# Routing of a mixture of experts: the six 1024-wide subtractions of a bf16 split on VectorE instead of GpSimd

## The diff under test

GpSimd's two loops over the subtractions are removed. VectorE gets the same six: the first subtraction of tile 0 after the residual of tile 1, that of tile 1 between the copies of the turned tiles 1 and 2, that of tile 2 between the two routing groups; the last subtractions of tiles 0 and 1 before the wait for the ranks, that of tile 2 behind `cum_ready`. GpSimd's wait for `parts_ready` 3 stays where it was.

```diff
--- before.py
+++ after.py
@@ -1192,17 +1192,6 @@
                             ("pt_done", 1), ("pool_pw", 3), ("csel_used", 1), ("chunks_used", CHUNKS)):
                 pool.sem_inc(S(name), n)
 
-            def first_rest(i):
-                n = TILES[i][1]
-                pool.wait_ge(S("hi_ready"), i + 1)
-                nc.gpsimd.tensor_tensor(rest[0:n, i, :], xm[i][0:n, :], parts[0:n, 0, i, :], ALU.subtract).then_inc(S("rest"), 1)
-
-            first_rest(0)
-            for i, (t0, n) in enumerate(TILES):
-                if i < 2:
-                    first_rest(i + 1)
-                pool.wait_ge(S("mid_ready"), i + 1)
-                nc.gpsimd.tensor_tensor(parts[0:n, 2, i, :], rest[0:n, i, :], parts[0:n, 1, i, :], ALU.subtract).then_inc(S("parts_ready"), 1)
             pool.wait_ge(S("parts_ready"), 3)
             pool.wait_ge(S("group_used"), 28)
 
@@ -1538,12 +1527,24 @@
                 v.tensor_tensor(x, x, bank(j)[0:n, 0:256], ALU.add).then_inc(S(f"pj_free{j % 2}"), 1)
                 dve.wait_ge(S(f"pj_free{j % 2}"), j // 2 + 1)
 
+            def first_rest(i):
+                n = TILES[i][1]
+                dve.wait_ge(S("hi_ready"), i + 1)
+                v.tensor_tensor(rest[0:n, i, :], xm[i][0:n, :], parts[0:n, 0, i, :], ALU.subtract).then_inc(S("rest"), 1)
+
+            def last_rest(i):
+                n = TILES[i][1]
+                dve.wait_ge(S("mid_ready"), i + 1)
+                v.tensor_tensor(parts[0:n, 2, i, :], rest[0:n, i, :], parts[0:n, 1, i, :], ALU.subtract).then_inc(S("parts_ready"), 1)
+
             for gg in range(3):
                 for i in range(3):
                     residual(gg, i)
             for i, (t0, n) in enumerate(TILES):
                 residual(3, i)
                 dve.sem_inc(S("x1_ready"), 1)
+                if i == 1:
+                    first_rest(0)
                 if i == 2:
                     turned_rows(0)
                 inv = inverse_rms(i, n, 1)
@@ -1552,6 +1553,7 @@
                 v.scalar_tensor_tensor(out=xm[i][0:n, :], in0=acc[0:n, i, :], scalar=inv, in1=nmb[0:n, :],
                                        op0=ALU.mult, op1=ALU.mult).then_inc(S("xm_ready"), 1)
             turned_rows(1)
+            first_rest(1)
             turned_rows(2)
 
             exps = cst[:, C_EXP:C_EXP + NE]
@@ -1563,6 +1565,8 @@
                 return [n] + [x[0:n] for x in top[i]]
 
             for group in ((0,), (1, 2)):
+                if group == (1, 2):
+                    first_rest(2)
                 for i in group:
                     n, lg, t8, i8, f8 = of(i)
                     dve.wait_ge(S("logits"), i + 1)
@@ -1595,6 +1599,8 @@
                     n, lg, t8, i8, f8 = of(i)
                     v.tensor_scalar(f8[:, 8:9], t8[:, 0:1], -1.0, None, ALU.mult).then_inc(S("top_ready"), 1)
 
+            last_rest(0)
+            last_rest(1)
             dve.wait_ge(S("ranks"), 1)
             dve.wait_ge(S("zeros_set"), 2)
             for i, (t0, n) in enumerate(TILES):
@@ -1609,6 +1615,7 @@
             do(v.tensor_tensor_scan(cumf[:, 2, 1:], ones[0:1, 0:NE], cumf[:, (MAXB - 2) % 2, 1:], 0.0, ALU.mult, ALU.add))
             do(v.tensor_copy(cum[:, :], cumf[:, 2, :]))
             dve.sem_inc(S("cum_ready"), 1)
+            last_rest(2)
 
             for i, (t0, n) in enumerate(TILES):
                 lg, t8, i8, f8 = (x[0:n] for x in top[i])
```

## What the kernel has to compute

```python
logits = jnp.dot(x, w_router) + b_router          # x: 320 rows, normalised
top_val, top_idx = lax.top_k(logits, 4)
gates = jax.nn.softmax(top_val, axis=-1)
# rows go to their experts, in blocks
gu = jnp.dot(xb, w_gate_up[e]) + b_gate_up[e]
g = jnp.minimum(gu[:, :D_FF], 7.0)
up = jnp.clip(gu[:, D_FF:], -7.0, 7.0)
hdn = (up + 1.0) * (g * jax.nn.sigmoid(1.702 * g))
out = jnp.dot(hdn, w_down[e]) + b_down[e]
y = sum over the 4 chosen experts of gate * out
```

## Baseline

| what | us |
|---|---|
| median of three runs (range) | 1308.88 (1308.01 to 1310.18) |
| profiled execution: time, span | 1307.82, 1306.1 |
| TensorE busy in the span | 1247.9 (96%) |
| VectorE busy | 467.4 (36%) |
| GpSimd busy | 255.1 (20%) |
| last mixer matmuls end; rank matmuls | 331.3; 349.92 to 352.41 |
| GpSimd clears `pt` | at 346.25, 0.37 long |
| GpSimd enters the expert loop; first gather | 354.07; 358.02 to 362.03 |
| first expert matmul | 363.16 |

### Profiler output for the unedited kernel

How to read it: one execution, slowest core, us unless ns; L and a number is a source line. 1 busy time by engine, 2 the same in 40 slices (tenths; PEclk the granted TensorE clock), 3 DMA queues, 4 the chain that set the end, 5 groups by cost and what they waited for, 6 DMA issues and landing times.

```text
span 1306.1 us, 22600 instructions
## 1 busy us (share of the span) xinstructions
PE 1247.9 (96%) x7932; PEld 566.5 (43%) x7933; DVE 467.4 (36%) x931; ACT 168.2 (13%) x299; POOL 255.1 (20%) x444
## 2 busy tenths in 40 slices
PE   7999999999599999999999999999999999999995
PEld 4666666667443333343333334333333343333332
DVE  5758757231732222232222223222222232222224
ACT  3651015102300000000000000000000000000002
POOL 1067760000421111112111111111111112111100
PEclk9999999999699999999999999999999999999998
DMA  8323331497379999999999999999999999999994
GB/s 223 97 65 97 97 97 65 132 319 302 146 295 417 421 421 423 422 422 422 422 422 422 422 422 422 422 422 422 422 422 422 422 422 423 422 422 422 423 422 182
DMA packets 97120, 440.89 MB, mean 338 GB/s; under 512 B 16100, under 2 KB 45312, under 8 KB 47936
## 3 DMA queue, kind: packets, MB, share of 16 engines
q1 hardware_dynamic: 94720, 439.31, 83.5%
q10 hardware_dynamic: 2368, 1.15, 0.3%
HBM read 437.97 MB, written 1.87 MB: 337 GB/s over the span
## 4 chain that ended last, share of the span: by engine, by line
PE 71%; SPq 10%; DVE 9%; DMA 4%; ACT 3%; issue 2%; POOL 0%; DVEq 0%; POOLq 0%; ACTq 0%
PE psum L828 27%; PE psum L866 14%; PE psum L491 13%; SPq L367 9%; PE psum L808 6%; DMA big<-in_w_gate_up_dram 4%; PE psum L747 3%; PE psum L469 2%; DVE m L1647 1%; DVE m L1650 1%; DVE m L1644 1%; PE psum L503 1%; ACT m L1114 1%; PE psum L590 1%; PE psum L838 1%
## 5 line engine op out<-in xcount | busy, mean ns | idle before, releaser
L828 PE MATMUL psum<-big,m 128*64 128x512 f32 x2048 | 474.0, 597 | 2.2 <-DVE m L1627 1.1
L1634 DVE TENSOR_TENSOR acc<-acc,psum 128x512 f32<-128x512 f32 (+1 forms) x198 | 126.9, 681 | 584.1 <-PE psum L808 584.1
L828 PEld LDWEIGHTS psum<-big,m 128*64 128x64 f32 x2048 | 137.4, 136 | 304.5 <-issue 277.0
L866 PE MATMUL psum<-big,m 128*64 128x512 f32 x1024 | 226.8, 595 | 0.0
L491 PE MATMUL psum<-big,m 128*128 128x320 f32 x576 | 167.3, 446 | 2.5 <-PE psum L491 0.9
L1232 POOL COPY m<-uT 96x64 bf16 x32 | 7.5, 234 | 675.7 <-PE psum L852 675.4
L491 PEld LDWEIGHTS psum<-big,m 128*128 128x128 f32 x576 | 109.6, 195 | 54.1 <-issue 13.6
L866 PEld LDWEIGHTS psum<-big,m 128*64 128x64 f32 x1024 | 71.3, 137 | 134.2 <-issue 129.5
L808 PE MATMUL psum<-m 64*128 64x512 f32 (+1 forms) x396 | 110.0, 632 | 3.9 <-DVE acc L1634 2.9
L1114 ACT ACTIVATE m<-m 128x512 f32<-128x512 f32 x32 | 20.2, 630 | 581.6 <-DVE m L1644 581.6
L794 PE MATMUL psum<-m 128*128 128x64 bf16 x2376 | 76.8, 195 | 5.6 <-POOLq L1228 5.6
(11 more groups left out here) (257 smaller groups left out, 818.1 us busy)
## 6 DMA issues: line engine op xcount, KB each, us to landing
big<-in_w_gate_up_dram SPq DMA_DIRECT2D x256, 1024.0 KB, 22.8
big<-in_w_down_dram SPq DMA_DIRECT2D x128, 1024.0 KB, 24.5
m<-in_w_in_dram SPq DMA_DIRECT2D x18, 1024.0 KB, 5.4
m<-in_w_s_glu_dram SPq DMA_DIRECT2D x8, 512.0 KB, 4.0
m<-in_w_out_dram SPq DMA_DIRECT2D x4, 1024.0 KB, 11.0
acc<-in_x_prompt_dram SPq DMA_DIRECT2D x4, 512.0 KB, 5.3
m<-in_w_ml_out_dram SPq DMA_DIRECT2D x2, 1024.0 KB, 5.0
out_dram<-acc SPq DMA_DIRECT2D x2, 512.0 KB, 2.6
```

Source lines behind the costliest of these rows:

```text
L828: mm = pe.matmul(psum[SLOT * hf:SLOT * hf + SLOT, GB + gu, :], xeT[:, c, :], big[:, base:base + 512], start=(c == 0), stop=(c == GU_CHUNKS ...
L866: mm = pe.matmul(psum[SLOT * hf:SLOT * hf + SLOT, DB, :], hT[:, m, half, :], big[:, base:base + 512], start=False, stop=(c == DN_CHUNKS - ...
L1634: v.tensor_tensor(x, x, psum[0:n, CB + hf, :], ALU.add).then_inc(S("added"), 1)
```

## Forecast, written ahead of the run

VectorE's serial chain binds from router to first expert matmul, then the weight stream. 7.0 us off, less 1.2, 1.2 and 0.2, puts the table 4.3 earlier; 2.6 kept from 1308.9 gives 1306.3 us, range 1304.3 to 1309.2.

## Timing with the edit

Run time stayed within half a per cent, down by 0.18%.

Over 20 runs of each the changed kernel took 1306.15 us (median, 1304.17 to 1307.97) and the kernel before 1307.95 us (1305.86 to 1310.18). The ratio is 0.9982, with a 95% interval of 0.9977 to 0.9988, so the gain is 2.4 us, between 1.6 and 3.0 (the two medians alone lie 1.8 apart): 0.18%, just short of 0.2%.

A forecast was written before the change was run, and what follows sets the result against it.

The forecast's parts named there:

- 7.0 us off VectorE's routing chain: Routing chain: with the six subtractions off GpSimd, the cast and masks on VectorE shrink from 8.0 to about 1.0 us.
- 1.22 us for each subtraction on VectorE: On VectorE: a 1024-wide subtraction estimated at 1.22 us, from 0.69 for a 512-wide subtract-like operation.
- 1.2 us in front of the first group, 1.2 in front of the second, 0.2 for the two under the rank matmuls: Routing: what VectorE pays for moved subtractions; the first hides in a wait; block table at 349.7 rather than 354.0, 4.3 earlier.
- GpSimd, which still waits for the last subtraction behind the table, keeps only 2.6 of it: Expert loop entry: last subtraction runs 349.75 to 350.97, then the clear; GpSimd off at 351.45, not 354.07: 2.6 of 4.3.
- The loads of the second expert stay where they are: Second expert's loads: the third first subtraction they wait for ends about 342.2 instead of 342.0; no change, idle queue time behind.
- After the first expert matmul the weight stream binds, and what starts the experts earlier is kept to the end: From the first expert matmul: TensorE waits between chunks for weights to land; an earlier expert start, 2.6 us, is kept.
- The way to slower: Gather and first 32 expert matmuls: TensorE's clock stays at 0.5, adding 7.2 us, 1313.5 us; slower by over 0.2% got 0.09.
- the worst case: Expert matmuls: low clock over the first 32, 7.2 us, doubles them; 1308.9 - 2.6 + 7.2 = 1313.5 us.

## Afterwards

### Why the prediction was right in sum, and where its terms were off

The main cause of the gain (1307.95 to 1306.15 us, ratio 0.9982) is that GpSimd's wide subtractions held up VectorE's small routing operations, and the change took them away. Before, a cast of 4 columns took 1.56 us and four 32-column masks 2.10 and 4.38 (for three); after, 0.17, 0.24 and 0.83. With the change in place and five subtractions added on GpSimd that nobody waits for, the masks took 1.95 and 5.88 us again and the kernel 1313.0 us, 4.6 us more than the kernel before (ratio 1.0035, 1.0022 to 1.0048) and so about 7 more than with the change alone.

Point by point:

- **7.0 us off VectorE's routing chain.** All of it fell in the first group, which shrank from 9.01 to 2.22 us, by 6.8. This held. It is no slowing in proportion: with only the three last subtractions on GpSimd, each held exactly one VectorE operation until it was done (a cast of 0.17 us took 1.89), and the kernel took 1309.33 us (ratio 1.0009, 1.0000 to 1.0018).
- **What is held.** The Trainium skill, SBUF — State Buffer, section Who interferes with whom, says that a VectorE instruction with two SBUF inputs contends with a GpSimd instruction that reads SBUF and not with one that only writes it, and that the two-port modes, which casts and one-input operations can enter, contend with GpSimd. The traces agree: with ten clears on GpSimd, which only write, in place of the five subtractions, the two-input masks took 0.83 us for three (5.88 against subtractions), the cast 0.77 and the one-input mask 0.98 (0.17 and 0.24 with GpSimd idle). The maximum, with one input, took 0.20 in every case. The kernel with the clears took 1307.73 us, ratio 0.9998 (0.9987 to 1.0008).
- **1.22 us for each subtraction on VectorE**, scaled from a 512-wide operation of 0.69. Measured 1.21 to 1.23.
- **Of them 1.2 us in front of the first group, 1.2 in front of the second, 0.2 for the two under the rank matmuls.** Measured 0.92, 1.13 and nothing. The first was less because the turn before it also gained: the product that makes `xm` of tile 1 had lasted 1.58 us beside a GpSimd subtraction and now 1.28. So the block table came 4.75 us sooner, not 4.3: these terms were mis-sized, and the forecast's own terms, 7.0 less 1.2, 1.2 and 0.2, add up to 4.4.
- **GpSimd, which still waits for the last subtraction behind the table, keeps only 2.6 of it.** Measured 2.83 at its first copy and 2.81 at the first expert matmul. With the wait taken away (the third remainder in another place) the gather came a further 1.95 us sooner, so the wait is real. But the forecast did not see what stands just behind it: VectorE's gates, which run until just before its copy of the gathered rows. With them the first matmul gained only 1.2 us of the 1.95, and the kernel's time none (1306.2 us, ratio 0.9985).
- **The loads of the second expert stay where they are.** They were issued 17.70 us after VectorE's residual addition of tile 0 before and 17.76 after.
- **After the first expert matmul the weight stream binds, and what starts the experts earlier is kept to the end.** This step was wrong in both halves. In the kernel before, TensorE, 96% busy, did not stand still for weights over the first 28 of 32 blocks (until 1172 us) and took 28.8 us for each at its own pace; that is why the lead was kept so far: 2.8 us at the first expert matmul and still 2.7 at the 28th gather of rows (there is one for each block). Where TensorE has caught up with the weights a block takes 29.8 us. The changed kernel reached that point one block earlier (at 1139 us), had 40 weight loads released by a transfer instead of 32, and its lead fell to 1.8 us by the 30th gather and 1.6 at the end of the trace. With all six subtractions left out the same happened: 5.3 us of lead at the first expert matmul and at the 28th gather, 4.6 at the 30th, and the time fell by 3.3 (2.1 to 4.4). The measured gain, 2.4 (1.6 to 3.0), is too coarse to tell 1.6 from 2.8; the loss is read from one trace of each kernel.
- **The way to slower: TensorE's clock stays low longer.** It did not happen in the changed kernel's trace: the granted clock, 0.50 when the gather began, had risen during it (0.88 over 356 to 358, 1.00 over the first expert matmuls), and the gather was even shorter (3.50 us for 4.00). It did happen in the trace of the kernel in which GpSimd does not wait for the last subtraction, over nearly all of the first 16 expert matmuls, where the worst case had assumed 32: 6.58 us for 3.65.

That the total came out right, 1306.3 forecast and 1306.15 measured, owes something to chance: the 0.45 us missed at the table was cancelled in part by the longer wait of GpSimd (1.9 us, not 1.7), the part of the lead that is lost to the weight stream was not in the sum, and the 1306.3 was counted from a first median of 1308.88 that 20 runs put at 1307.95. The difference is the fairer test: 2.6 forecast, 2.4 (1.6 to 3.0) measured, or 1.8 between the two medians.

### What to carry to other kernels

When operations of a few dozen columns on VectorE last as long as an instruction that runs on GpSimd at that time, the cost of the GpSimd work is not its own length but what it holds up; look for it in VectorE's rows and not in GpSimd's waits. Here moving the work to VectorE paid although VectorE now spends 1.21 us on each subtraction, because most of them landed in gaps of its chain; half a move paid nothing, as three subtractions left on GpSimd gave back the whole gain. After such a move, check each engine that waits for the last moved piece, and the work queued right behind that wait, before counting the gain. And read a lead again late in the kernel: a stream that the leading engine catches up with can take a part of it, here about 1 us of 2.8.

### What the runs showed of the hardware that was not expected

- TensorE's clock can take back a gain of this size. Two traces, of the kernel without GpSimd's wait and of the kernel with the last subtractions on GpSimd, have most of the first 16 expert matmuls at a granted clock of 0.50, 6.58 and 5.73 us long; in the other five they take 3.65. In all seven TensorE had done the bf16 gather just before, mostly at 0.50, after 5.6 to 7.8 us without matmuls. The length of that pause does not tell them apart: it was 5.6 us in both slow traces and in the kernel before.
- The same shows at the end, and costs less than it looks. These are the last pair of combining matmuls and VectorE's addition behind it, in the kernel before and in the changed one:

```profile
1295.74 1.07 PE L808 MATMUL psum<-m 64*64 64x512 f32 x4 [1.47 <-DVE acc L1634]
...
1297.57 1.27 DVE L1634 TENSOR_TENSOR acc<-acc,psum 64x512 f32<-64x512 f32 x2
```

```profile
1292.47 1.97 PE L808 MATMUL psum<-m 64*64 64x512 f32 x4 [1.47 <-DVE acc L1641]
...
1294.48 1.28 DVE L1641 TENSOR_TENSOR acc<-acc,psum 64x512 f32<-64x512 f32 x2
```

  In the changed kernel the mean granted clock from 1291 to 1303 is 0.53 and the pair takes 0.9 us longer, but the addition starts only 0.2 us later, counted from the pair's start (2.01 us for 1.83), since VectorE works on another tile until about then anyway. In the traces with five idle subtractions and with ten clears the pair before it is slow too, 2.08 us for 1.13, and there VectorE waits: its next addition starts 0.95 us later.
